# The order of the first loads: all weights of the first modulation ahead of the row tiles and projection units

## What was changed

In SyncE's order the bias row of the modulation moves ahead of the second wide unit, the fourth wide unit moves ahead of the first two row tiles, and those ahead of the first two projection units. On ScalarE the high splits of these two units and the issue of the constants move from in front of the norm to behind the squares of the first two row tiles, and the squares of later tiles are written in another loop with the same order. On VectorE the low split of the first unit moves behind the shift of the first tile, that of the second unit behind the whole norm.

```diff
--- before.py
+++ after.py
@@ -717,15 +717,15 @@
                     sp.dma_start(wide_raw[n][:, a:b, :], v[:, a:b, :]).then_inc(wide_in[n][half], 16)
 
             wide_unit(0)
+            sp.wait_ge(wide_clear, 1)
+            sp.dma_start(wide_row[0:2, :], I["ada_b"][0:1, 0:2 * D].to_broadcast([2, 2 * D])).then_inc(wide_bias, 16)
             for n in range(1, WIDES - 1):
                 wide_unit(n)
-            sp.wait_ge(wide_clear, 1)
-            sp.dma_start(wide_row[0:2, :], I["ada_b"][0:1, 0:2 * D].to_broadcast([2, 2 * D])).then_inc(wide_bias, 16)
             gain_loads("norm0")
+            wide_unit(WIDES - 1)
+            x_moves("norm0", range(2))
             for n in range(2):
                 k_unit(n, I["even_w_in"][0], 4 * n, 4, 0, MLA_IN)
-            x_moves("norm0", range(2))
-            wide_unit(WIDES - 1)
             x_moves("norm0", range(2, NT))
             sp.wait_ge(tz_ready, 1)
             sp.dma_start(rpb[:, 48:48 + 31], I["na_rpb"][0].rearrange("h r c -> (h r) c")).then_inc(tz_in, 16)
@@ -1436,11 +1436,17 @@
                           bank(6 + r % 2).rearrange("p (k r) -> p k r", k=4), ACT.Copy).then_inc(t_hi, 1)
 
                 if not y:
-                    for t in range(T + 2):
-                        if 1 <= t <= T:
-                            square_x(t - 1)
-                        if t >= 2:
-                            turned_hi(t - 2)
+                    square_x(0)
+                    square_x(1)
+                    for u in range(2):
+                        w_loaded(u)
+                        split_hi(u, u, 4 * MLA_IN)
+                    for dst, src in CONSTS:
+                        act.dma_start(dst, src, allow_slow_non_contiguous=True).then_inc(const_in, 16)
+                    for t in range(T):
+                        turned_hi(t)
+                        if t + 2 < T:
+                            square_x(t + 2)
                     return
                 act.wait_ge(g_lo, base(name, "g"))
                 if not h:
@@ -1717,11 +1723,6 @@
                 act.wait_ge(spread, b + 1)
                 n, v = b // 2, b % 2
                 A(mod_row[2][v][:, n * WIDE:(n + 1) * WIDE], bank(b, WIDE), ACT.Copy).then_inc(shift_out, 1)
-            for u in range(2):
-                w_loaded(u)
-                split_hi(u, u, 4 * MLA_IN)
-            for dst, src in CONSTS:
-                act.dma_start(dst, src, allow_slow_non_contiguous=True).then_inc(const_in, 16)
             norm("norm0")
             sizes = [4 * 512] * 2 + [4 * 256] * 2 + [2 * 8 * MLA_D, 16 * NOPE] + [2048] * 2
             in_projection(0, sizes)
@@ -1827,6 +1828,9 @@
                         split_h("norm0", t - 2)
                     if 1 <= t <= T:
                         shift_h("norm0", t - 1, h_tok[(t - 1) % 2])
+                    if t == 1:
+                        split_lo(0, 0, 4 * MLA_IN)
+                split_lo(1, 1, 4 * MLA_IN)
 
             def scale_h(name, q, x, h):
                 V.scalar_tensor_tensor(out=h, in0=x, scalar=rsx[:, q:q + 1], in1=mod_row[1][q // LT],
@@ -2242,8 +2246,6 @@
                                                    in1=h_tok[1][:, cols], op0=ALU.add, op1=ALU.mult))
             for n in range(WIDES - 1):
                 wide_bias_add(n)
-            for u in range(2):
-                split_lo(u, u, 4 * MLA_IN)
             wide_bias_add(WIDES - 1)
             dve.wait_ge(gain_in, 16 * (base("norm0", "gain") + 1))
             for n in range(2, WIDES):
```

## The computation

```python
sc = jax.nn.silu(c)
scc = jax.nn.silu(c_ctx)
mod_lat = [m[:, None, :] for m in jnp.split(sc @ ada_w[layer] + ada_b[layer], 6, axis=-1)]
mod_ctx = jnp.split(scc @ ada_w[layer] + ada_b[layer], 6, axis=-1)
h_lat = modulate(x, pre_mix_g[layer], mod_lat[0], mod_lat[1])     # rms_norm(x, g) * (1 + scale) + shift
h_ctx = modulate(ctx, pre_mix_g[layer], mod_ctx[0], mod_ctx[1])
p_lat = h_lat @ even_w_in[i]
p_ctx = h_ctx @ even_w_in[i]
```

## The kernel as it stood

| | |
|---|---|
| time, median of 3 | 1773.92 us (1773.48 to 1778.62) |
| the profiled execution | 1778.1 us, its span 1776.4 us |
| TensorE matmuls busy | 1690.2 us, 95% of the span |
| VectorE busy | 1026.4 us, 58% |
| ScalarE busy | 643.3 us, 36% |
| TensorE busy from 0 to 50 us | 24.95 us |
| TensorE busy from 70 to 120 us | 50.00 us |

### One profiled run, no edit

The page is one execution under the profiler, slowest core; times in us unless marked ns, Lnnn a source line. Parts: engine busy times, 40 slices in busy tenths (PEclk is TensorE's granted clock), DMA queues, the critical chain, the costliest instruction groups (busy, mean ns, idle before and its releaser), DMA issues.

```text
span 1776.4 us, 26976 instructions
## 1 busy us (share of the span) xinstructions
PE 1690.2 (95%) x10042; PEld 1354.4 (76%) x10042; DVE 1026.4 (58%) x1938; ACT 643.3 (36%) x1090; POOL 278.0 (16%) x394
## 2 busy tenths in 40 slices
PE   5899899999999999999999999999999999999996
PEld 1777566668898888888878778876678888888885
DVE  2666565763747777777775681257653644444453
ACT  2413555663421212212234342245543433233351
POOL 0423332330300000000000031145420300000000
PEclk9999999999999999999999999999999999999998
DMA  8579532275623343443342443362403443331233
GB/s 302 180 240 306 139 85 49 46 94 171 199 57 96 98 139 108 129 120 117 100 153 93 177 166 136 118 179 60 129 10 114 136 117 97 94 94 60 94 131 118
DMA packets 265528, 224.27 MB, mean 126 GB/s; under 512 B 75224, under 2 KB 226136, under 8 KB 265432
## 3 DMA queue, kind: packets, MB, share of 16 engines
q1 hardware_dynamic: 257370, 206.42, 39.3%
q0 software_dynamic: 6048, 14.87, 2.2%
q10 hardware_dynamic: 2016, 1.71, 0.3%
HBM read 193.71 MB, written 29.25 MB: 126 GB/s over the span
## 4 chain that ended last, share of the span: by engine, by line
PE 84%; DVE 5%; ACT 3%; DMA 3%; issue 2%; SPq 1%; POOL 1%; ACTq 0%; DVEq 0%
PE ps L1252 30%; PE ps L852 11%; PE ps L854 10%; PE ps L853 10%; PE ps L1047 5%; PE ps L1129 5%; PE ps L1092 4%; PE ps L1262 2%; PE ps L1084 1%; PE ps L909 1%; ACT arena L1552 1%; PE ps L1236 1%; PE ps L1237 1%; PE ps L1238 1%; DMA wide_raw<-in_ada_w 1%
## 5 line engine op out<-in xcount | busy, mean ns | idle before, releaser
L852 PE MATMUL ps<-w_hi,act_hi 128*128 128x512 f32 (+2 forms) x952 | 368.6, 387 | 2.4 <-DVE act_lo L1750 1.3
L854 PE MATMUL ps<-w_hi,act_lo 128*128 128x512 f32 (+2 forms) x952 | 364.1, 382 | 0.0
L853 PE MATMUL ps<-w_lo,act_hi 128*128 128x512 f32 (+2 forms) x952 | 364.0, 382 | 0.0
L1750 DVE TENSOR_TENSOR w_lo<-w_raw,w_hi 128x2048 fp32r<-128x2048 f32 (+4 forms) x114 | 206.8, 1815 | 248.1 <-ACT w_hi L1401 247.4
L1252 PE MATMUL ps<-act_lo,w_hi 128*128 128x512 f32 (+1 forms) x912 | 277.9, 359 | 0.0
L1252 PE MATMUL ps<-act_hi,w_hi 128*128 128x512 f32 (+1 forms) x912 | 276.2, 357 | 0.0
L1252 PE MATMUL ps<-act_hi,w_lo 128*128 128x512 f32 (+1 forms) x912 | 274.4, 355 | 0.0
L1401 ACT ACTIVATE w_hi<-w_raw 128x2048 fp32r<-128x2048 f32 (+3 forms) x108 | 168.5, 1561 | 269.5 <-PE ps L854 234.5
L852 PEld LDWEIGHTS ps<-w_hi,act_hi 128*128 128x128 f32 x952 | 179.1, 188 | 42.2 <-issue 8.8
L854 PEld LDWEIGHTS ps<-w_hi,act_lo 128*128 128x128 f32 x952 | 179.0, 188 | 33.9
L853 PEld LDWEIGHTS ps<-w_lo,act_hi 128*128 128x128 f32 x952 | 179.2, 188 | 32.5
(11 more groups left out here) (129 smaller groups left out, 2019.3 us busy)
## 6 DMA issues: line engine op xcount, KB each, us to landing
arena<-in_ada_w SPq DMA_DIRECT2D x44, 1024.0 KB, 9.0
w_raw<-in_ffn_up SPq DMA_DIRECT2D x88, 512.0 KB, 5.3
w_raw<-in_ffn_down SPq DMA_DIRECT2D x88, 256.0 KB, 3.0
w_raw<-in_odd_w_in SPq DMA_DIRECT2D x20, 512.0 KB, 4.5
arena<-mods SPq DMA_DIRECT2D x16, 512.0 KB, 6.4
proj_odd<-arena POOLq DMA_DIRECT2D x26, 256.0 KB, 2.5
x_after_mix<-arena SPq DMA_DIRECT2D x10, 512.0 KB, 2.9
arena<-x_after_mix SPq DMA_DIRECT2D x10, 512.0 KB, 5.2
```

Source lines behind the costliest of these rows:

```text
L852: mm(out_, s_hi, m_hi, start=start, stop=False)
L853: mm(out_, s_hi, m_lo, start=False, stop=False)
L854: return mm(out_, s_lo, m_hi, start=False, stop=stop)
L1750: V.tensor_sub(out_, full, hi.bitcast(fp32)).then_inc(sem_, 1)
```

## A guess before measuring

The prediction took the head to be bound by the wait for the first modulation's last weights, with TensorE nearly always busy from about 50 us. The first eviction, 8.5 us earlier, gave 1773.9 - 8.5 = 1765.4 us, range 1761.5 to 1770.

## Timing with the edit

The edit hardly moved the run time (-0.36%).

The changed kernel takes 1770.69 us (median of 17 runs, 1767.11 to 1776.02); the kernel before, timed 17 times beside it, takes 1778.62 us (1773.07 to 1781.31). The ratio is 0.9964, 95% interval 0.9954 to 0.9974: 6.4 us faster, between 4.6 and 8.2. (The two medians themselves differ by 7.93 us, which lies inside this interval.) The time lies 0.7 us above the predicted range, and by the ratio the gain is three quarters of the 8.5 us that were forecast. The 17 runs of the kernel before include the three that the prediction started from, and their median is 4.7 us above the median of those three.

What follows compares the result with a forecast made beforehand.

Steps and rivals of the forecast that it cites:

- What bounds the head, and which way it goes: Kernel head: nothing is normalised before the first modulation's last 512 columns; 0.87 chance of faster by over 0.3%.
- The landing of the modulation weights and the first scaling: Head: last modulation unit lands near 26 to 27 us instead of 35.9; first scaling near 33, 9 to 10 us earlier.
- The first eviction of a turned tile "at about 38 us": Head, ScalarE: first copy of a turned tile out of PSUM at about 38 us against 46.45, 8.5 us gained.
- The low splits "cost 0 to 1 us": VectorE in the first norm: two splits, 3.69 us together, moved to where they should cost 0 to 1 us.
- The shift should reach the end: Behind the norm: TensorE is full and its progress releases later loads, so the 8.5 us gain reaches the kernel's end.
- The time itself: Whole kernel: 1773.9 - 8.5 = 1765.4 us, range 1761.5 to 1770.
- The strongest way to the other side: First tile's path: late projection units put splits (3.69 us) and constant issues (5.2 us) in series, using up 9 us; about 1775 us.

## Looking back

### Why the prediction was wrong in its time, and what held

**What bounds the head, and which way it goes: held, and it is the cause.** The prediction said that no row can be normalised before the last weights of the first modulation are there, and that loading them earlier makes the kernel faster. The main cause of the 6.4 us that were gained is that these weights land by 27.2 us instead of 35.9 (34.4 and 34.5 in two further traces of the kernel before), together with the removal of the splits and of the constants' issues from the path between them and the first row tile. Neither part does it alone. With the new order of the loads alone the kernel took 1779.63 us (ratio 1.0007, interval 0.9998 to 1.0016); with the splits and the constants' issues moved alone 1781.33 us (1.0023, 1.0011 to 1.0035); with both 1770.69 us (0.9964, 0.9954 to 0.9974). The forecast was faster, with a chance of 0.87 for more than 0.3%; the measured 0.36% has an interval of 0.26 to 0.46%. Which of the moved pieces of work (high splits, constants' issues, low splits) has to move was not tried one by one, and the bias row was not moved alone.

**The landing of the modulation weights and the first scaling: near, but in part by luck.** The landing was put at 26 to 27 us and the first scaling near 33 us, from bytes ahead in the queue over the rate of the stretch. The trace has 27.2 and 32.73 us, the second trace of the changed kernel 27.5 and 33.05. The sum gave the constants, which share the DMA engines with these weights in the kernel before, 1.2 MB and up to 3 us. They are 1.50 MB in the trace, and of the 7.6 us by which the weights land earlier on average, the 2.75 MB moved behind them are worth 6.9, so that about 0.7 us are left for the constants (1.9 against the first trace of the kernel before). That the first scaling came near 33 us all the same is due to a step that the prediction did not work out: from landing to scaling the changed kernel needs 5.5 us, where the kernel before needed 7.0, 8.2 and 8.3 in its three traces. In the first pair of traces the matmuls explain this: 1.07 instead of 1.94 us and, for the spread, 3.70 instead of 4.30 us, together 1.5 us, at a granted clock of 1.00 instead of 0.50 in the first part of that path.

**The first eviction of a turned tile "at about 38 us": this is the term of the gain that was mis-sized.** It was measured at 39.46 us. The step took the second projection unit to land near 33 us and the constant issues to last 5.2 us, which is 38.2. The unit landed at 33.9 us, and the issues (eleven of them, not ten) took 5.5 us, from 33.91 to 39.41. This makes the gain 6.99 us at this point where 8.5 were forecast; on the average of three traces before and two after it is 6.5. With the constants issued behind later tiles the first eviction came at 36.84 us, and the second tile's shift and the first matmul of the later modulation 1.5 to 2.1 us earlier, which shows that the issues, and not the landing of the unit, held it.

**The low splits "cost 0 to 1 us": held for the head.** With the old order of the loads and the splits inside the norm, the second tile was shifted 1.0 us later than in the first trace of the kernel before (1.7 and 1.8 later than in the two others). In the changed kernel the same split (35.20 to 37.08 us) is covered by the wait for ScalarE, whose eviction comes at 39.46 us; the second, behind the last tile (62.52 to 64.40 us), is not waited for by TensorE, which is busy for all of 60 to 70 us.

**"The shift should reach the end": this step failed in part.** The prediction called TensorE full behind the norm, so that nothing could be lost there. It is not full: between 160 and 173 us it waits for the last load of modulation weights, 4.1 us on average in three traces before and 5.9 in two after. The head, up to the first matmul of the later modulation near 80 us, is 6.4 us ahead on average; 4.7 us of this are left when that load has landed, 4.1 us at 419 us (415.5 against 419.6) and 4.2 us at 1362 us. Why the wait is longer is open. The executions' times, 6.4 us apart with an interval of 4.6 to 8.2, cannot tell 4 from 6 us well, so that their agreement with the 6.4 us of the head is no proof that the head's gain arrives whole.

**The time itself: the level it started from was low, and this is most of the miss.** The sum was 1773.9 - 8.5 = 1765.4 us. 1773.92 us was the median of three runs; all 17 runs gave 1778.62 us, and 23 in another job 1777.57. Of the 5.3 us between 1765.4 and 1770.69, 4.7 are this level, and 0.6 what the difference of the medians (7.93 us) lacks of 8.5; by the ratio it lacks 2.1. 1773.92 times 0.9964 would be 1767.5 us, inside the range of 1761.5 to 1770; the range had no room for a shift of its base by several microseconds.

**The strongest way to the other side** in the prediction was that splits and issues would use up the whole gain. They used up 3.3 of 10.25 us (10.25 at the first scaling, 6.99 at the first eviction).

From 150 to 170 us of the changed kernel the DMA engines are fully busy (share 1.04 and 1.02), with 3.93 MB of SyncE's queue and 3.35 MB of GpSimd's side by side, and that is where the wait of 6.0 us stands. The Trainium skill, "DMA: Bandwidth & Descriptors", section "Issuing engines are not separate DMA queues", says that DMAs started by the scalar, sync or gpsimd engine run on the same 16 engines and interleave. The trace agrees.

### What to carry to other kernels

Where the DMA engines are busy all the time, put first what the first dependent stage waits for: in the changed kernel the last modulation weights, the first row tile and the two projection units landed in the order of their issue, by 27.2, 28.5, 31.9 and 33.9 us. Work out the landing times from bytes ahead over the rate in the trace. Then look at every engine's program for work on what now lands last, and move it behind the critical step in the same change: here either move alone gained nothing. Issues of small loads are work of the engine that makes them (about 0.5 us each here), and eleven of them on an engine that evicts are worth placing in its idle gaps. Start a forecast from many runs: here the median of the first three lay 4.7 us below that of all 17, more than half of the gain that was forecast.

### What was not expected of the hardware

- An issue can hold SyncE for long when many loads are ahead of it. The issue of the bias row took 0.32 us behind one modulation unit in the kernel after, and 2.55 us behind three in the kernel before. The load of the gains, now the one behind three units, took 2.61 us to issue in the kernel after, and 0.37 us in the kernel before, where it came behind the long issue of the bias:

```profile
3.43 0.32 SPq L721 DMA_DIRECT2D arena<-in_ada_b  x1
...
8.43 2.61 SPq L609 DMA_DIRECT2D arena<-in_pre_mix_g  x1
```

- Both heads run part of their matmuls at the lower clock. From 40 to 50 us the granted clock is 0.65 in the changed kernel, a mixture of its levels of 1.2 and 2.4 GHz, after only 2.99 us of matmuls in the ten microseconds before; in the kernel before it is 0.66 from 30 to 40 us and 0.80 from 40 to 50 (the third number from the end in each row):

```profile
30.00:40.00 10.00, 5.44 (x20) 1.56 (x21) 4.71 (x4) 4.95 (x6) 1.48 (x4) 0.66 0.77 264
40.00:50.00 10.00, 4.02 (x14) 2.07 (x14) 8.66 (x10) 2.23 (x4) 0.89 (x2) 0.80 0.34 105
```

  In the changed kernel the projection's first matmuls take 0.55 us, later ones 0.35:

```profile
45.37 0.55 PE L852 MATMUL ps<-w_hi,act_hi 128*128 128x416 f32 x1
...
47.29 0.35 PE L852 MATMUL ps<-w_hi,act_hi 128*128 128x416 f32 x1
```

  The Trainium skill, "TensorE: Matmul & The Clock Gate", Part 1, says that the throttled state is the default and that activity releases it. The rows agree with that: TensorE had run without a pause from 42.56 us on when the matmuls got shorter.
